# Hybrid decoder layer: memory keys and values multiplied as split three-term products instead of plain fp32 ones

## The chip, the cores and the metric

The kernel runs on one core of one Trainium2 chip. The metric is the device time of one execution in microseconds (us), as the median of several runs. The profile shows one execution, engine by engine: PE (TensorE, the matmuls), DVE (VectorE), ACT (ScalarE), POOL (GpSimd) and SP (SyncE, which here only issues transfers).

## The reference

One decoder layer on 256 tokens of width 1024: three token mixers side by side, merged by sigmoid gates, then an expert stage (32 experts, top 4). The change touches the third mixer, the cross-attention into 256 memory rows:

```python
h = rms_norm(x, norm_mix[l])
z = h @ w_in[l]
y_a = dilated_mixture_attention(...)      # three groups of queries, keys, values: aq, ak, av
y_b = rwkv7_time_mix(...)                 # the recurrent mixer
y_c = memory_cross_attention(z[..., OFF_CQ:OFF_GATE], rms_norm(mem, mem_norm[l]), w_mem_kv[l], ...)
# inside: k, v = jnp.split(mem_n @ w_mem_kv, 2, axis=-1)     256 x 1024 by 1024 x 1024, float32
x = x + merged @ w_out[l]
x = x + moe_ffn(rms_norm(x, norm_ffn[l]), ...)               # weights of 32 experts, 402.7 MB
```

## The kernel before, in words

The work is a hand-written list of stages, `ORDER`. Each engine walks through the list and does its own part of each stage; semaphores tie the parts together. On one engine everything stays in that order, so an engine that waits for one thing also holds back all that stands behind it. The stages around the change are, in order: `rz` 0 to 3 (the recurrent mixer's projections, 14 products named by number), `normm` (memory rows scaled and transposed), `kk_raw`, `lora` (12 small low-rank products), `kk` (head sums and a long chain on DVE), `ck` (memory keys), `bonus`, `tilde` (DVE and ACT only), `cv` (memory values), `tok` (many 64x64 turns), `cq` (memory queries), `L`, `ckq_T`, `attn_s`, then the gates, the inversion steps, the three attention groups and at the end `wo` and the experts.

A projection with weights from `w_in` is a split product. The weight is cut into quarters of 128x1024 numbers. For each quarter ACT writes a rounded copy, `w_hi` (function `high_parts`), DVE writes the rest, raw minus rounded, to `w_lo` (function `low_parts`), and PE makes three products of a faster number format (fp32r) per tile: hi by hi, hi by lo, lo by hi. There are four quarter buffers, so a quarter's copy waits until PE has used the quarter four before it. `quarters(stage)` says how many quarters a stage uses; `FIRST_QUARTER` numbers them. Each engine prepares quarters at fixed places of the list, some way ahead of PE, and a stage with whole-token projections prepares all its own quarters and three more before its own body:

```python
if n:
    low_parts(q + (n if st in ("cq", "aq", "ak", "av") else 1) + QUARTERS - 1)
```

The memory keys and values are the exception before the change: `memory_tiles` multiplies the transposed memory rows `memT` (the buffer `merged`) with the raw weights in plain fp32, which the trace records as two instructions for each product. Its weights, `mk` and `mv`, are loaded whole into three raw slots and are held there until the products are done.

Results of PE go to eight banks in rotation. `claim` takes the next bank and first waits until the result written there eight claims earlier has been read out. POOL takes squares and roots (`kksq_ready`, `rstd_ready`). The expert stage at the end streams the expert weights from memory.

Of the kernel before, what the change touches and what calls it, by code (L numbers as in the profile page):

```python
# [40 lines left out]
P = 128  # L41
# [66 lines left out]

def quarters(stage, arg):

    return {"rz": 4 if arg != 3 else 2, "cq": 4, "aq": 4, "ak": 4, "av": 4, "gates": 2}.get(stage, 0)


def weight_loads():

    lasts = {"ck": 5, "cv": 5, "gates": 3.3, "L": 2, "tok": 3, "attn_s": 3, "attn_t": 3, "inv_a": 1, "inv_b": 2, "seq": 2}  # L120
    out, free, held, now, q, after = {}, [-9.0] * RAW, [-1] * RAW, 0.0, 0, -1
    for i, (st, a) in enumerate(ORDER):
        names = {"rz": [("r", a, h) for h in range(2 if a != 3 else 1)], "ck": [("mk", 0, 0), ("mk", 0, 1)],
                 "cv": [("mv", 0, 0), ("mv", 0, 1)]}.get(st, [])
        if st in ("cq", "aq", "ak", "av"):
            names = [(st, a, 0), (st, a, 1)]
        if st == "gates":
            names = [("g", a[0], a[1])] + ([("wb", a[0], a[1] // 2)] if a[1] % 2 == 0 else [])
        takes = lasts.get(st, quarters(st, a))
        for n, name in enumerate(names):  # L130
            slot = free.index(min(free))
            after, held[slot] = max(after, held[slot]), -1
            if name[0] in PLAIN:
                out[name] = (None, slot, after)
                held[slot] = ORDER.index((st, (a[0], a[1] + 1))) if st == "gates" else i
                if st == "ck":
                    after = ORDER.index(("tilde", 0))
                free[slot] = now + takes * (2 if st == "gates" else 1)
            else:
                out[name] = (q, slot, after)  # L140
                free[slot] = now + 2 * n - 2
                q += 2
        now += takes
    return out


PLAIN = ("mk", "mv", "wb")
RAW = 3
QUARTERS = 4
FIRST_QUARTER = {o: sum(quarters(*p) for p in ORDER[:i]) for i, o in enumerate(ORDER)}  # L150
# [14 lines left out]
def build(nc, A, out):  # L165
    ctx = ExitStack()
    with ctx:
# [25 lines left out]
        gains = sb("gains", [P, 4, HD])  # L193
        x = sb("x", [P, NT, D])
        A1 = sb("A1", [P, 6, 1024])
        PY = sb("PY", [P, 4096])
        PP, yT = PY[:, 0:3072], PY[:, 3072:4096].rearrange("p (h t) -> p h t", t=T)
        merged = sb("merged", [P, KC, T])
# [250 lines left out]
        def _(pe):  # L449
# [59 lines left out]
                done(ins, kind)  # L509
                quarter_done[q] = (Filled(kind), ledger[(kind, tuple(idx))][1])  # L510

            def token_quarters(kind, idx, q0, halfway=None):

                tiles = [claim(kind, *idx, t) for t in range(NT)]
                for q in range(q0, q0 + 4):
                    pe.wait_ge(S("w_lo_ready"), q + 1)
                    hi, lo = part_quarter(w_hi, q), part_quarter(w_lo, q)
                    for t, bank in enumerate(tiles):
                        for k in range(2):
                            kc, ts_ = 2 * (q - q0) + k, slice(t * P, (t + 1) * P)  # L520
                            mm(bank[:, :], h_hi[:, kc, ts_], hi[:, k, :], start=(kc == 0), stop=False)  # L521
                            mm(bank[:, :], h_hi[:, kc, ts_], lo[:, k, :], start=False, stop=False)  # L522
                            ins = mm(bank[:, :], h_lo[:, kc, ts_], hi[:, k, :], start=False, stop=(kc == KC - 1))  # L523
# [28 lines left out]
            def memory_tiles(kind, weight):  # L552

                tiles = [claim(kind, t) for t in range(NT)]
                for h in range(2):
                    w = raw(pe, (weight, 0, h))
                    for t, bank in enumerate(tiles):
                        for k in range(4):
                            kc = 4 * h + k
                            ins = mm(bank[:, :], memT[:, kc, t * P:(t + 1) * P], w[:, k * W:(k + 1) * W],  # L560
                                     start=(kc == 0), stop=(kc == KC - 1))
                        if h:
                            done(ins, kind)

            def heads_turn(kind, srckind, src):
                for t in range(NT):
                    if srckind[0] == "A":
# [6 lines left out]
                    done(ins, kind)  # L574

            def ck(_):
                for t in range(NT):
                    for half in range(2):
                        drained(pe, "mT", t, half)
                memory_tiles("ck", "mk")  # L580

            def cv(_):
                memory_tiles("cv", "mv")

            def cq(_):
                token_quarters("cq", (), FIRST_QUARTER[("cq", 0)])
# [423 lines left out]
        def _(dve):  # L1010
# [75 lines left out]
            def normx(_):  # L1086
# [6 lines left out]
                low_parts(1)  # L1093
                for i in range(4):
                    ps = filled(dve, "hT", i % 2, i // 2)
                    dve.wait_ge(S("h_hi_ready"), i + 1)
# [5 lines left out]
                    drain(ins, "hT")  # L1102

            def normm(_):
                scaled("mem", memx, memx, "memn_ready", 2)
                turned("mT", "mem_norm", memT)

            dst_rz = [ch(r_), ch(k_), ch(v_), wag]

            def rz(i):  # L1110
                for c in range(quarters("rz", i)):
                    n = 4 * i + c
                    low_parts(n + QUARTERS)
                    ps = filled(dve, "rz", n)
                    dve.wait_ge(S("rz_scaled"), n + 1)
                    d = dst_rz[i][:, c, 1:T]
                    drain(stt(d, ps[:, 0:T - 1], vcol("r_mu", n), d, ALU.mult, ALU.add), "rz")

            def kk_raw(_):
                drained(dve, "rz", 13)  # L1120

                for p in range(PAIRS):
                    ins = ts(ch(kk)[:, p, :], ch(k_)[:, p, :], vcol("r_k_k", p), None, ALU.mult)
                    if p % 2:
                        ins.then_inc(S("kk_raw"), 1)

            def kkn(_):

# [248 lines left out]
            for st, arg in VECTOR_ORDER:  # L1377
# [6 lines left out]

                n, q = quarters(st, arg), FIRST_QUARTER[(st, arg)]
                if n:
                    low_parts(q + (n if st in ("cq", "aq", "ak", "av") else 1) + QUARTERS - 1)
                if st in stages:
                    stages[st](arg)
                if not n and st not in ("vec", "normx"):  # L1390
# [124 lines left out]
        def _(act):  # L1515
# [33 lines left out]
            def normx(_):  # L1549
# [8 lines left out]
                for i in range(4):  # L1558
                    ps = filled(act, "hT", i % 2, i // 2)
                    cols, chs, ts_ = half_of(i)  # L1560
                    for j in range(4):
                        c = chs.start + j
                        ins = a.activation(h_hi[:, c, ts_], ps[:, j * P:(j + 1) * P], ACT.Copy, scale=vcol("norm_mix", c))
                    ins.then_inc(S("h_hi_ready"), 1)

            def angle(_):
                act.wait_ge(S("mem_landed"), 16)
# [20 lines left out]
            def lora(_):  # L1588
                drained(act, "rz", 13)
                a.activation(wag[0:64, 0, :], wag[0:64, 0, :], ACT.Tanh).then_inc(S("wlo_ready"), 1)  # L1590
                a.activation(wag[:, 1, :], wag[:, 1, :], ACT.Sigmoid).then_inc(S("wlo_ready"), 1)
                for p in range(PAIRS):
                    ps = filled(act, "lw", p)
                    drain(a.activation(ch(sgw)[:, p, :], ps[:, 0:T], ACT.Sigmoid, bias=vcol("r_w0", p)), "lw")
# [134 lines left out]
            for i, (st, arg) in enumerate(ORDER):  # L1729
# [2 lines left out]

                n, q = quarters(st, arg), FIRST_QUARTER[(st, arg)]
                if n:
                    high_parts(q + (n if st in ("cq", "aq", "ak", "av") else 1) + QUARTERS - 1)
# [364 lines left out]
```

## Time and profile before

| | |
|---|---|
| median of 3 runs | 1393.3 us (1392.78 to 1394.08) |
| the profiled execution's own time | 1393.22 us |
| its span in the profile | 1391.4 us |
| PE busy | 1307.4 us, 94% |
| DVE, ACT, POOL busy | 489.4, 293.7, 69.5 us |

The profiled execution lies 0.08 us under the median, and 1.8 us of its time lie outside the span. Busy time of PE counts the time in which at least one matmul is under way; matmuls overlap, so their number times the length of one gives more. The distance between the starts of two matmuls says how fast PE works.

### The profile page before, as it was taken

What the parts mean: (1) busy time and instruction counts of PE and PEld (TensorE: products, weight loads), DVE (VectorE), ACT (ScalarE), POOL (GpSimd) and SP (SyncE); (2) the same over time, 40 slices, a digit from 0 to 9 for tenths busy, and PEclk for the clock granted to TensorE, in tenths of its full rate; (3) what the DMA queues carried; (4) which work ended last, traced back from release to release, by engine and by line L of the source; (5) the groups of instructions that cost most, each with busy time, mean ns of one, the idle gap of its engine ahead of it and who ended that gap; (6) DMA issues with size and microseconds to landing.
All of it is one profiled execution on the core that took longest, in us unless ns stands there. A gap on an engine that the chain in (4) does not pass through costs nothing.

```text
span 1391.4 us, 20336 instructions
## 1 busy us (share of the span) xinstructions
PE 1307.4 (94%) x8281; PEld 700.6 (50%) x8281; DVE 489.4 (35%) x898; ACT 293.7 (21%) x608; POOL 69.5 (5%) x114
## 2 busy tenths in 40 slices
PE   6999999999999999999999998989889898898988
PEld 6858988877896543343343333333334333342332
DVE  5566445656642333223223222322222232222322
ACT  6544335443521110011001000100001000000000
POOL 0011123312000000000000000000000000000000
PEclk9999999999999999999999999999999999999999
DMA  9333342432478899999999999999999999999996
GB/s 298 122 109 105 122 151 93 137 108 92 151 269 304 343 428 428 399 428 428 427 429 429 429 428 428 429 428 429 429 427 429 429 429 429 429 427 429 429 428 280
DMA packets 70084, 464.74 MB, mean 334 GB/s; under 512 B 6254, under 2 KB 26440, under 8 KB 45320
## 3 DMA queue, kind: packets, MB, share of 16 engines
q1 hardware_dynamic: 69508, 459.61, 80.7%
q10 hardware_dynamic: 516, 4.28, 0.8%
q8 instruction: 43, 0.70, 0.2%
q14 instruction: 17, 0.14, 0.0%
HBM read 462.83 MB, written 1.05 MB: 333 GB/s over the span
## 4 chain that ended last, share of the span: by engine, by line
PE 58%; DMA 36%; DVE 3%; ACT 1%; issue 1%; SPq 0%; POOL 0%; DVEq 0%; ACTq 0%
PE bank L926 17%; DMA ring<-in_exp_w 15%; DMA PY<-in_exp_w 10%; DMA A<-in_exp_w 10%; PE bank L949 7%; PE bank L608 3%; PE bank L796 3%; PE bank L898 3%; PE bank L521 2%; PE bank L522 2%; PE bank L523 2%; PE bank L506 2%; PE bank L886 2%; PE bank L507 2%; PE bank L508 2%; PE bank L806 2%
## 5 line engine op out<-in xcount | busy, mean ns | idle before, releaser
L926 PE MATMUL bank<-ring,merged 128*64 128x512 f32 x1504 | 334.7, 595 | 25.2 <-DMA ring<-in_exp_w 25.2
L926 PEld LDWEIGHTS bank<-ring,merged 128*64 128x64 f32 x1504 | 104.5, 137 | 249.5 <-issue 201.7
L1423 DVE TENSOR_TENSOR x<-x,bank 128x512 f32<-128x512 f32 x128 | 82.1, 683 | 388.9 <-PE bank L898 388.9
L1522 ACT ACTIVATE A<-bank 128x512 f32<-128x512 f32 x90 | 52.1, 597 | 471.0 <-PE bank L926 447.2
L1030 DVE TENSOR_TENSOR w_lo<-ring,w_hi 128x1024 fp32r<-128x1024 f32 x78 | 95.9, 1243 | 90.6 <-ACT w_hi L1522 90.6
L949 PE MATMUL bank<-ring,gains 128*64 128x512 f32 x480 | 109.6, 598 | 0.0
L1417 DVE TENSOR_TENSOR merged<-bank,ffn_gain 128x512 f32<-128x512 f32 x34 | 23.4, 688 | 212.9 <-PE bank L886 212.9
L1522 ACT ACTIVATE w_hi<-ring 128x1024 fp32r<-128x1024 f32 x78 | 81.2, 1059 | 79.4 <-PE bank L523 41.9
L506 PE MATMUL bank<-h_hi,w_hi 128*128 128x256 f32 x304 | 90.1, 296 | 1.8 <-DVE h_lo L1100 1.5
L508 PE MATMUL bank<-h_hi,w_lo 128*128 128x256 f32 x304 | 85.9, 283 | 0.0
L507 PE MATMUL bank<-h_lo,w_hi 128*128 128x256 f32 x304 | 85.9, 283 | 0.0
L1522 ACT ACTIVATE const<-bank 128x512 f32<-128x512 f32 (+1 forms) x65 | 31.8, 489 | 219.5 <-PE bank L941 106.1
L949 PE MATMUL bank<-ring,A 128*64 128x512 f32 x288 | 67.8, 601 | 7.7 <-DMA ring<-in_exp_w 4.7
L898 PE MATMUL bank<-const 64*128 64x512 f32 x256 | 72.3, 641 | 0.0
L886 PEld LDWEIGHTS bank<-const,xn 128*128 128x128 f32 x544 | 63.3, 192 | 13.8 <-issue 13.8
L886 PE MATMUL bank<-const,xn 128*128 128x128 f32 x544 | 67.8, 278 | 0.7 <-DVE const L1346 0.7
L926 PE MATMUL bank<-PY,merged 128*64 128x512 f32 x256 | 58.2, 596 | 7.5 <-DMA PY<-in_exp_w 7.5
L521 PE MATMUL bank<-w_hi,h_hi 128*128 128x512 f32 x160 | 63.9, 400 | 0.0
L926 PE MATMUL bank<-A,merged 128*64 128x512 f32 x256 | 58.0, 594 | 5.5 <-DMA A<-in_exp_w 5.4
L523 PE MATMUL bank<-w_hi,h_lo 128*128 128x512 f32 x160 | 62.4, 390 | 0.0
L522 PE MATMUL bank<-w_lo,h_hi 128*128 128x512 f32 x160 | 62.3, 390 | 0.0
L949 PEld LDWEIGHTS bank<-ring,gains 128*64 128x64 f32 x480 | 31.8, 136 | 55.7 <-issue 53.9
(271 smaller groups left out, 1467.6 us busy)
## 6 DMA issues: line engine op xcount, KB each, us to landing
ring<-in_exp_w SPq DMA_DIRECT2D x142, 2048.0 KB, 32.9
PY<-in_exp_w SPq DMA_DIRECT2D x23, 2048.0 KB, 33.9
A<-in_exp_w SPq DMA_DIRECT2D x23, 2048.0 KB, 34.0
ring<-in_w_in SPq DMA_DIRECT2D x39, 1024.0 KB, 5.2
ring<-in_w_branch SPq DMA_DIRECT2D x6, 1024.0 KB, 4.9
ring<-in_w_mem_kv SPq DMA_DIRECT2D x4, 1024.0 KB, 5.3
EA<-in_exp_w ACTq DMA_DIRECT2D x2, 2048.0 KB, 10.6
EA<-in_exp_w SPq DMA_DIRECT2D x2, 2048.0 KB, 12.9
```

The costliest lines, as they stand in the source:

```text
L506: mm(bank[:, 0:T], hi[:, kc, :], h_hi[:, kc, :], start=(kc == 0), stop=False)
L507: mm(bank[:, 0:T], hi[:, kc, :], h_lo[:, kc, :], start=False, stop=False)
L508: ins = mm(bank[:, 0:T], lo[:, kc, :], h_hi[:, kc, :], start=False, stop=(kc == KC - 1))
L521: mm(bank[:, :], h_hi[:, kc, ts_], hi[:, k, :], start=(kc == 0), stop=False)
L522: mm(bank[:, :], h_hi[:, kc, ts_], lo[:, k, :], start=False, stop=False)
L523: ins = mm(bank[:, :], h_lo[:, kc, ts_], hi[:, k, :], start=False, stop=(kc == KC - 1))
L886: ins = mm(bank[:, kc % 4 * 2 * CAP:(kc % 4 + 1) * 2 * CAP], xn[:, t, kc * P:(kc + 1) * P], G[:, t, :], start=(t == 0), stop=(t == NT - 1))
L898: mm((C0, C1)[half][:, :], GTw[s, t * P:(t + 1) * P], ysb[s, :], start=True, stop=True).then_inc(S("c_filled"), 1)
L926: ins = mm(bank[hs, :], xgT[:, j // 2, kc, j % 2 * CAP:(j % 2 + 1) * CAP], w[:, row * 2 * D + c * W:row * 2 * D + (c + 1) * W], start=(kc ...
L949: ins = mm(YB[hs, :], actT[j % 2][:, (2 * c + s) * CAP:(2 * c + s + 1) * CAP], w[:, c * D + half * W:c * D + (half + 1) * W], start=(s + c ...
L1030: tt(part_quarter(w_lo, q), raw_quarter(dve, q), part_quarter(w_hi, q).bitcast(F32), ALU.subtract).then_inc(S("w_lo_ready"), 1)
L1522: return a.activation(o, i, ACT.Copy)
```

## The change: what it does

- `ck` and `cv` become split products with four quarters each (numbers 14 to 21; all later quarters move up by eight). `memory_tiles` is gone, `token_quarters` takes the rows to multiply as an argument.
- Memory rows are split too. In stage `lora` ACT copies `memT` rounded into `mem_hi` (four pieces of 128x512), behind its two functions on the low-rank inputs and ahead of the read-outs of the low-rank products; then it prepares quarters up to 17. At the end of `kk_raw` DVE subtracts into `mem_lo` (four pieces) and prepares quarters up to 17.
- The scaling of the memory rows (`scaled`) moves from `normm` to the end of `rz` 2, so that it stands ahead of PE's transposes.
- The raw slots no longer hold memory weights until they are used. A new buffer pair lies where `PY` will lie later.

```diff
-    return {"rz": 4 if arg != 3 else 2, "cq": 4, "aq": 4, ...}.get(stage, 0)
+    return {"rz": 4 if arg != 3 else 2, "ck": 4, "cv": 4, "cq": 4, "aq": 4, ...}.get(stage, 0)
...
-PLAIN = ("mk", "mv", "wb")
+PLAIN = ("wb",)
...
+            mem_hi, mem_lo = part("mem_hi", [P, KC, T]), part("mem_lo", [P, KC, T])
...
-            def token_quarters(kind, idx, q0, halfway=None):
+            def token_quarters(kind, idx, q0, halfway=None, rows=(h_hi, h_lo)):
...
             def ck(_):
-                for t in range(NT):
-                    for half in range(2):
-                        drained(pe, "mT", t, half)
-                memory_tiles("ck", "mk")
+                pe.wait_ge(S("mem_lo_ready"), 2 * NT)
+                token_quarters("ck", (), FIRST_QUARTER[("ck", 0)], rows=(mem_hi, mem_lo))
 
             def cv(_):
-                memory_tiles("cv", "mv")
+                token_quarters("cv", (), FIRST_QUARTER[("cv", 0)], rows=(mem_hi, mem_lo))
...
             def normm(_):
-                scaled("mem", memx, memx, "memn_ready", 2)
                 turned("mT", "mem_norm", memT)
...
+                if i == 2:
+                    scaled("mem", memx, memx, "memn_ready", 2)
...
+                for t in range(NT):
+                    for half in range(2):
+                        cols = (slice(None), slice(4 * half, 4 * half + 4), slice(t * P, (t + 1) * P))
+                        dve.wait_ge(S("token_hi_ready"), 5 + 2 * t + half)
+                        tt(mem_lo[cols], memT[cols], mem_hi[cols].bitcast(F32), ALU.subtract).then_inc(S("mem_lo_ready"), 1)
+                low_parts(FIRST_QUARTER[("ck", 0)] + QUARTERS)
...
-                    low_parts(q + (n if st in ("cq", "aq", "ak", "av") else 1) + QUARTERS - 1)
+                    low_parts(q + (n if st in ("ck", "cv", "cq", "aq", "ak", "av") else 1) + QUARTERS - 1)
...
+                for t in range(NT):
+                    for half in range(2):
+                        cols = (slice(None), slice(4 * half, 4 * half + 4), slice(t * P, (t + 1) * P))
+                        drained(act, "mT", t, half)
+                        copy(mem_hi[cols], memT[cols]).then_inc(S("token_hi_ready"), 1)
+                high_parts(FIRST_QUARTER[("ck", 0)] + QUARTERS)
```

On ACT, where stage `lora` goes over from the low-rank inputs (`ring<-ring`) to the read-outs of the low-rank products (`EA<-bank`), there stood before:

```order
L1590 ACTIVATE ring<-ring 64x256
L1591 ACT_TABLE_LOAD
L1591 ACTIVATE ring<-ring 128x256
L1594 ACTIVATE EA<-bank,vecT 128x256
L1596 ACTIVATE EA<-bank,vecT 128x256
```

In the changed kernel there stands (line numbers are its own):

```order
L1582 ACTIVATE ring<-ring 64x256
L1583 ACT_TABLE_LOAD
L1583 ACTIVATE ring<-ring 128x256
L1514 ACTIVATE mem_hi<-merged 128x4x128 x4
L1514 ACTIVATE w_hi<-ring 128x1024
L1592 ACTIVATE EA<-bank,vecT 128x256
```

Five instructions now stand ahead of the first read-out: the four memory copies and the copy of quarter 17.

On DVE, from the end of the chain of stage `kk` (its last row writes what the `bonus` product reads) over the key norms of `ck` (`A<-bank,rst,gains`), the read-out of `bonus` (`ring<-bank,ring`) and the five operations of `tilde` to the next quarters, there stood before:

```order
L1147 SCALAR_TENSOR_TENSOR EA<-ring,vecT 128x256 x4
L1171 SCALAR_TENSOR_TENSOR A<-bank,rst,gains 128x128 x8
L1154 TENSOR_TENSOR ring<-bank,ring 128x512 x2
L1159 SCALAR_TENSOR_TENSOR ring<-EA 128x1024
L1160 TENSOR_TENSOR EA<-EA 128x1024
L1161 TENSOR_TENSOR EA<-EA,ring 128x1024
L1162 TENSOR_TENSOR ring<-ring 128x1024
L1163 TENSOR_TENSOR ring<-ring,EA 128x1024
L1030 TENSOR_TENSOR w_lo<-ring,w_hi 128x1024 x7
```

In the changed kernel, for the same stretch:

```order
L1139 SCALAR_TENSOR_TENSOR EA<-ring,vecT 128x256 x4
L1016 TENSOR_TENSOR w_lo<-ring,w_hi 128x1024 x3
L1163 SCALAR_TENSOR_TENSOR A<-bank,rst,gains 128x128 x8
L1146 TENSOR_TENSOR ring<-bank,ring 128x512 x2
L1151 SCALAR_TENSOR_TENSOR ring<-EA 128x1024
L1152 TENSOR_TENSOR EA<-EA 128x1024
L1153 TENSOR_TENSOR EA<-EA,ring 128x1024
L1154 TENSOR_TENSOR ring<-ring 128x1024
L1155 TENSOR_TENSOR ring<-ring,EA 128x1024
L1016 TENSOR_TENSOR w_lo<-ring,w_hi 128x1024 x8
```

Three quarters (18 to 20, the first three of `cv`) now stand ahead of the key norms. Quarter 21, the last of `cv`, is the first of the eight behind `tilde`.

## Rows read from the trace of the kernel before

**Rows 1.** The page: span, PE's busy time, the DMA engines' busy tenths in 40 slices.

```profile
span 1391.4 us, 20336 instructions
...
PE 1307.4 (94%) x8281; PEld 700.6 (50%) x8281; DVE 489.4 (35%) x898; ACT 293.7 (21%) x608; POOL 69.5 (5%) x114
...
DMA  9333342432478899999999999999999999999996
```

**Rows 2.** What PE waited for, 0 to 420 us: total, times, longest (us).

```profile
PE bank L737 <- ACT A L1522: 4.1, 3, 2.0
...
PE bank L482 <- DVE A L1073: 1.8, 1, 1.8
```

**Rows 3.** SP in order of time: the first five pieces of expert weights (start, us).

```profile
434.90 2.55 SPq L1951 DMA_DIRECT2D ring<-in_exp_w  x5
```

**Rows 4.** PE in order of time, 57 to 112 us: start, length, line, operation, count [idle before].

```profile
58.77 3.40 PE L482 MATMUL bank<-const,A 128*128 128x128 f32 x16 [1.81 <-DVE A L1073]
62.10 5.31 PE L550 MATMUL bank<-ring,EA 64*128 64x256 f32 x24
67.24 1.88 PE L596 MATMUL bank<-EA,const 128*128 128x512 f32 x4
68.96 13.90 PE L560 MATMUL bank<-ring,merged 128*128 128x512 f32 x32
82.69 1.88 PE L601 MATMUL bank<-EA,const 128*128 128x512 f32 x4
...
98.23 3.95 PE L608 MATMUL bank<-const,ring 64*64 64x64 f32 x128
...
103.98 0.50 PE L521 MATMUL bank<-w_hi,h_hi 128*128 128x512 f32 x1
...
111.61 0.39 PE L521 MATMUL bank<-w_hi,h_hi 128*128 128x512 f32 x1
```

**Rows 5.** Busy time by stretch, granted TensorE clock third from the end (1.00 is 2.4 GHz).

```profile
59.00:62.00 3.00, 3.00 (x16) 2.77 (x14) 2.41 (x4) 1.90 (x3) 0.00 (x0) 0.52 0.00 0
62.00:63.00 1.00, 1.00 (x6) 0.57 (x5) 0.84 (x3) 0.00 (x0) 0.00 (x0) 0.74 0.00 0
```

**Rows 6.** ACT in order of time, columns as in rows 4.

```profile
60.51 0.42 ACT L1591 ACTIVATE ring<-ring 128x256 f32<-128x256 f32 x1
63.02 0.47 ACT L1594 ACTIVATE EA<-bank,vecT 128x256 f32<-128x256 f32 x1 [2.10 <-PE bank L550]
...
71.83 1.15 ACT L1616 ACTIVATE EA<-EA 128x512 f32<-128x512 f32 x2
...
98.84 1.99 ACT L1522 ACTIVATE w_hi<-ring 128x1024 fp32r<-128x1024 f32 x2
```

**Rows 7.** DVE in order of time, columns as in rows 4.

```profile
57.57 0.48 DVE L1117 SCALAR_TENSOR_TENSOR ring<-bank,vecT,ring 128x255 f32<-128x255 f32 x1 [2.39 <-ACT ring L1586]
57.97 1.41 DVE L1073 TENSOR_SCALAR A<-A,rst 128x1024 f32<-128x1024 f32 x2
...
68.30 0.69 DVE L1131 TENSOR_SCALAR EA<-bank 128x512 f32<-128x512 f32 x1 [3.57 <-PE bank L596]
...
78.49 1.67 DVE L1147 SCALAR_TENSOR_TENSOR EA<-ring,vecT 128x256 f32<-128x256 f32 x4
...
85.51 1.13 DVE L1171 SCALAR_TENSOR_TENSOR A<-bank,rst,gains 128x128 f32<-128x128 f32 x4 [2.26 <-POOL rst L1828]
86.55 1.28 DVE L1154 TENSOR_TENSOR ring<-bank,ring 128x512 f32<-128x512 f32 x2
87.75 1.22 DVE L1159 SCALAR_TENSOR_TENSOR ring<-EA 128x1024 f32<-128x1024 f32 x1
...
99.92 2.36 DVE L1030 TENSOR_TENSOR w_lo<-ring,w_hi 128x1024 fp32r<-128x1024 f32 x2 [6.29 <-ACT w_hi L1522]
```

**Rows 8.** POOL in order of time: its difference of two 128x1024 arrays in stage kk.

```profile
72.27 2.35 POOL L1850 TENSOR_TENSOR EA<-EA 128x1024 f32<-128x1024 f32 x1 [6.42 <-DVE EA L1135]
```

**Rows 9.** Line L1140 alone, DVE: shortest, median, longest (ns); first and last start.

```profile
L1140 DVE TENSOR_TENSOR EA<-EA x2: 679/1680/2680, 72.5 to 75.1; 128x512 f32<-128x512 f32 x2
```

More of the change, by code:

```diff
@@ L109, in quarters @@
 def quarters(stage, arg):
-    return {"rz": 4 if arg != 3 else 2, "cq": 4, "aq": 4, "ak": 4, "av": 4, "gates": 2}.get(stage, 0)
+    return {"rz": 4 if arg != 3 else 2, "ck": 4, "cv": 4, "cq": 4, "aq": 4, "ak": 4, "av": 4, "gates": 2}.get(stage, 0)
 def weight_loads():
-    lasts = {"ck": 5, "cv": 5, "gates": 3.3, "L": 2, "tok": 3, "attn_s": 3, "attn_t": 3, "inv_a": 1, "inv_b": 2, "seq": 2}
+    lasts = {"gates": 3.3, "L": 2, "tok": 3, "attn_s": 3, "attn_t": 3, "inv_a": 1, "inv_b": 2, "seq": 2}
     out, free, held, now, q, after = {}, [-9.0] * RAW, [-1] * RAW, 0.0, 0, -1
@@ L135, in weight_loads @@
                 held[slot] = ORDER.index((st, (a[0], a[1] + 1))) if st == "gates" else i
-                if st == "ck":
-                    after = ORDER.index(("tilde", 0))
                 free[slot] = now + takes * (2 if st == "gates" else 1)
@@ L195, in build @@
         A1 = sb("A1", [P, 6, 1024])
+        with ExitStack() as until_experts:
+            mem_hi, mem_lo = part("mem_hi", [P, KC, T]), part("mem_lo", [P, KC, T])
         PY = sb("PY", [P, 4096])
@@ L510, in channel_quarter @@
                 quarter_done[q] = (Filled(kind), ledger[(kind, tuple(idx))][1])
-            def token_quarters(kind, idx, q0, halfway=None):
+            def token_quarters(kind, idx, q0, halfway=None, rows=(h_hi, h_lo)):
+                t_hi, t_lo = rows
                 tiles = [claim(kind, *idx, t) for t in range(NT)]
@@ L520, in token_quarters @@
                             kc, ts_ = 2 * (q - q0) + k, slice(t * P, (t + 1) * P)
-                            mm(bank[:, :], h_hi[:, kc, ts_], hi[:, k, :], start=(kc == 0), stop=False)
-                            mm(bank[:, :], h_hi[:, kc, ts_], lo[:, k, :], start=False, stop=False)
-                            ins = mm(bank[:, :], h_lo[:, kc, ts_], hi[:, k, :], start=False, stop=(kc == KC - 1))
+                            mm(bank[:, :], t_hi[:, kc, ts_], hi[:, k, :], start=(kc == 0), stop=False)
+                            mm(bank[:, :], t_hi[:, kc, ts_], lo[:, k, :], start=False, stop=False)
+                            ins = mm(bank[:, :], t_lo[:, kc, ts_], hi[:, k, :], start=False, stop=(kc == KC - 1))
                         if q == q0 + 3:
@@ L550, in lora @@
                         done(mm(claim(kind, p)[:, 0:T], lhs, rhs, start=True, stop=True), kind)
[L552 to L563, printed above, removed]
             def heads_turn(kind, srckind, src):
@@ L1095, in normx @@
                     ps = filled(dve, "hT", i % 2, i // 2)
-                    dve.wait_ge(S("h_hi_ready"), i + 1)
+                    dve.wait_ge(S("token_hi_ready"), i + 1)
                     cols, chs, ts_ = half_of(i)
@@ L1563, in normx @@
                         ins = a.activation(h_hi[:, c, ts_], ps[:, j * P:(j + 1) * P], ACT.Copy, scale=vcol("norm_mix", c))
-                    ins.then_inc(S("h_hi_ready"), 1)
+                    ins.then_inc(S("token_hi_ready"), 1)
             def angle(_):
@@ L1734, in _ @@
                 if n:
-                    high_parts(q + (n if st in ("cq", "aq", "ak", "av") else 1) + QUARTERS - 1)
+                    high_parts(q + (n if st in ("ck", "cv", "cq", "aq", "ak", "av") else 1) + QUARTERS - 1)
                 if st in stages:
```

## The prediction, made before the changed kernel was run

> **What bounds the kernel now.** I read the page first. PE is busy 94% of the span, and the DMA engines stand at 9 tenths from the middle of the second third to the end [rows 1]: the expert stage streams weights that can't start before the mixers give buffers free. The first expert pieces are issued at 434.9 us [rows 3]. Up to there the question is what PE waits for, so I read its waits next: in 420 us the largest entries are 4.1 and 1.8 us [rows 2]. PE is the chain of the mixers, and what reaches `cq` earlier or later on PE moves the start of the expert stream by the same amount, and with it the end. So the whole change can be costed by one number: when PE starts `cq`, now 103.98 [rows 4]. The reader is to see in rows 4 that ahead of it PE never stops from 58.77 on.
>
> **What PE gains.** `ck` takes 13.9 us in plain fp32 (32 records, two for each of 16 products); `cv` stands between `bonus` (82.69 and 1.88 long) and 98.23 and takes about as long [rows 4]. A split stage has 48 matmuls of 128x512. In `cq` the 33rd start after 103.98 is at 111.61, 0.23 us each [rows 4]: 48 make 11.0, a quarter of twelve 2.75. Each stage saves 2.9, both 5.8.
>
> The transposes of the memory rows begin 1.81 us late, waiting for the scaling [rows 4]. Scaled in `rz` 2 they can start at 57.0 and end by 60.4 even at their old pace. But the low-rank products then wait for ACT's second function, which ends at 60.93 [rows 6]. They start at 61.0, not 62.1: 1.1 gained of 1.8. The scaling takes 1.41 of DVE, which idles 2.39 ahead of each late `rz` product [rows 7]: hidden there, and 1.4 on PE if it were not.
>
> **What is added, and where it lies.** ACT: four copies of 128x512 and one of 128x1024 stand ahead of the read-outs. Two of 128x1024 take 1.99 [rows 6], so a whole one is 1.0, a half one 0.5: 3.0 together. From 60.93 that gives 64.0 for the first read-out, against 63.02 [rows 6]. The first eight of the twelve low-rank products need no read-out of their own; the last four and the two head sums behind them do, so ACT's lateness comes back to PE if PE is not late itself.
>
> Clock: after PE's 1.8 us of idleness its granted clock stood at 0.5 (1.2 GHz) from 59.0 to 62.5 [rows 5], so about 3.5 us at half speed, 1.75 lost. In the new kernel PE is idle for about 2 us ahead of the low-rank products instead (transposes over at about 59, ACT at 60.93). I take the same dip there: the products last 5.2 + 1.75 and end at 68.0, the head sums (1.88 [rows 4]) at 69.9, where they ended at 69.1. Without the dip PE is held by the read-outs (64.0 plus five to six of 0.4 each) and the sums end at 68.2. These are the two bounds of this step: 69.9 taken, 68.2 the other.
>
> DVE's chain of `kk` starts when the first head sum is there (68.30) and ends at 80.16 [rows 7], on which `bonus` waits. Taken: 0.75 later, 80.9. Its other bound: ACT's roots only 1.0 later (first one at 73.5 from 72.5 [rows 6]), and the long operation of the pair L1140 gone. That one took 2680 ns where its twin took 679, and it lay beside POOL's difference from 72.27 to 74.62 [rows 8, 9]. If DVE reaches it after POOL is done, 73.5 + 1.4 + 4.35 (75.81 to 80.16 [rows 7]) gives 79.2. The Trainium skill (SBUF — State Buffer, "SBUF: two separate sides") states that DVE and GpSimd share a port pair as an exclusive lock, which a DVE operation with two SBUF inputs cannot get while a GpSimd operation that reads SBUF holds it; the trace's 2680 ns agree. By that rule the four new subtractions for `mem_lo`, two SBUF inputs each, would lose up to 1.1 us to POOL's squares of `kk_raw`; by the shorter row nothing. DVE idles from 64.73 to 68.30 [rows 7]. With the scaling (1.41) gone from ahead of it and the transposes not at half clock, that idleness starts at about 62.4; four subtractions of 0.68 and quarter 17 (1.2) end at 66.3, or at 67.7 with the loss and some wait for the last copy. The first head sum comes at 67.3 to 69.0. Both readings cost nothing, or 0.4 at most.
>
> **The new wait.** PE runs `ck` from 69.9 to 80.9, `bonus` to 82.8, `cv` from there. Its fourth quarter is due after three of 2.75: 91.1. What does that quarter, 21, wait for? On DVE it stands behind `tilde` (the order of DVE above). From 80.9: three quarters 18 to 20 at 1.18 (2.36 for two [rows 7]), 3.55; two key norms at 1.04 to 1.13, 2.2; read-out of `bonus` 1.2; the five operations of `tilde`, each as long as a quarter's (1.22 [rows 7]), 5.9; quarter 21, 1.2. Sum 14.05, so it is ready at 94.95. PE stands idle 3.85 us in the middle of `cv`. Queued behind it on PE are the rest of `cv`, `tok` and `cq`. ACT's copy of quarter 21 stands behind the squares of `ck` (about 1.1 after 80.9) and three exponentials, about 1.0 each as a copy of that width is [rows 6]: done by 86.1, so it is not the last. The transfers are not either: the memory weights no longer wait for a product, only for their slots' quarters, and that of quarter 21 can start while `rz` 3 runs.
>
> From 94.95: a quarter 2.75, `tok` 5.75 (98.23 to 103.98 [rows 4]), which makes 103.45: 0.5 earlier than 103.98. Then the clock: an idle stretch twice as long as the one that was followed by the dip will be followed by one too, 0 to 1.75 us; half of the dip may pass in the idleness itself, so I take 0.9. Sum for the taken bounds: 103.98 - 0.5 + 0.9 = 104.4, 0.4 later. Other bound (68.2, 79.2): quarter due at 89.5, ready at 93.2, `cq` at 101.7 plus 0.9, 1.4 earlier. With the profiled time of 1393.22 the two give 1393.6 and 1391.8 (1.8 outside the span in both); the run shown lies 0.08 under the median, so nothing is added. I put the likeliest at 1393.3, near the bound with the dip, since rows 5 show one. In short: 5.8 + 1.1 us are gained on PE, and nearly all of it is given back as idleness, since DVE became the chain from the head sums to `tilde`.
>
> Costed at nothing: quarters 14 to 16 in `rz` 3 (DVE idles the 2.39 per product of [rows 7] and needs 1.2, and ACT, which it waits for, needs 1.0; if not covered, up to 1.2 each on PE); quarters 22 to 28 ahead of or in `cq`, where seven stood before, from 99.92 on [rows 7], without a wait on PE (not covered, 1.2 each); the expert stage, untouched.
>
> **The rivals.**
> Full gain: DVE keeps up, quarter 21 is in time. Then PE reaches `tok` at 93.9 (or 92.3) just as `tilde` ends, and `cq` at 99.6 (or 98.0): 4.4 to 6.0 us earlier, 1387.2 to 1388.8. For it speaks only that in the old kernel `tilde` was over at 87.75 + 5.9 = 93.65, 4.6 ahead of `tok` [rows 4, 7]; against it the order on DVE. Partly so (a wait under 1.6 us with its dip) it still is over 0.2%.
> Slower by the clock: PE idles twice, and if the granted clock stays at half through the last quarter and `tok`, 8.5 us more are lost, 1393.2 - 0.5 + 8.5 = 1401.2. It decides from 3.3 us of loss on, nearly two dips as long as the one of rows 5. Against it: that dip ended 3.7 us after work began again at 58.77 [rows 4, 5]. The Trainium skill (TensorE: Matmul & The Clock Gate, Part 1) states that the engine runs at 1.2 GHz unless it has been busy, and that gaps bring it back to that; rows 5 agree. This is the rule that speaks against trading fp32 work for idleness.
> No effect at the end: the expert stream sets the end and starts by something else than PE's progress. Then 1393.2, no change.
>
> **How the numbers follow.** About 2.8 us (0.2%) are what a measurement of this kernel can tell from no change. The wait in `cv` eats the gain, net within that: 0.58. Full or half of the gain: 0.24. Slower by the clock or a longer wait: 0.12. No effect: 0.06. The range leaves out the full gain below 1389 and the long clock loss above 1396.5; its bounds hold the cases 1391.8 and 1393.6 with 2.8 us for the unmeasured parts of a half gain, and 2.9 for a dip that costs its whole 1.75 with a wait 1.1 longer.
>
> **What would show it.** In the changed profile: `ck` and `cv` at 0.227 us a matmul; transposes with no wait ahead and a gap of 2 us behind; ACT's first read-out at 64.0; PE waiting 3 to 4 us in `cv` for the subtraction of quarter 21, with the five operations of `tilde` just ahead of it on DVE; a clock under 1.00 around 95; `cq` starting between 101.5 and 105; the first expert piece displaced by the same amount. I am wrong if there is no wait in `cv`, or if `cq`'s shift does not reappear at 434.9 and at the end.

## The result and the profile after

| | before | after |
|---|---|---|
| median of 18 runs each | 1393.6 us (1391.71 to 1394.7) | 1397.55 us (1393.94 to 1400.59) |
| ratio, with its 95% interval | | 1.0027 [1.002, 1.0034] |
| profiled execution, its span | 1393.22, 1391.4 us | 1398.5, 1396.7 us |

The change makes the kernel 4 us slower; the execution profiled lies another 0.95 us above the median. The 4 us are outside the predicted range (1389.0 to 1396.5), and on the side to which I gave 0.12. The new kernel also scatters: 6.7 us between its runs, where before had 3.0, and the time follows the mean granted clock of a run. Its runs at a mean of 0.998 or more took 1393.9 to 1396.1 us, those at 0.993 or less 1399.8 to 1400.6.

The page of the profile after, span and engines; PE's busy time is the same as before to 0.4 us, and its weight loads (PEld) rose by 7 [rows 1]:

```profile
span 1396.7 us, 20439 instructions
...
PE 1307.0 (94%) x8313; PEld 707.9 (51%) x8313; DVE 501.3 (36%) x910; ACT 304.0 (22%) x620; POOL 73.1 (5%) x114
```

So 5.8 us of fp32 work were taken away and PE is not less busy: something stretched. PE in order of time, for comparison with [rows 4]:

```profile
56.61 1.91 PE L482 MATMUL bank<-const,A 128*128 128x128 f32 x16
...
60.84 8.98 PE L551 MATMUL bank<-ring,EA 64*128 64x256 f32 x24 [2.32 <-issue]
69.62 2.79 PE L582 MATMUL bank<-EA,const 128*128 128x512 f32 x4
...
98.86 0.80 PE L522 MATMUL bank<-w_hi,mem_hi 128*128 128x512 f32 x1 [4.88 <-DVE w_lo L1016]
...
103.35 3.95 PE L594 MATMUL bank<-const,ring 64*64 64x64 f32 x128
...
109.09 0.50 PE L522 MATMUL bank<-w_hi,h_hi 128*128 128x512 f32 x1
```

Three things stand here. The transposes start without a wait and take 1.91 us, at full clock. The low-rank products behind the new 2.32 us gap take 8.98 us instead of 5.31, and the head sums 2.79 instead of 1.88. In `cv` PE waits 4.88 us for the subtraction of quarter 21. `cq` starts at 109.09, 5.1 us later than the 103.98 of before. The same distance is there at the first expert pieces, on SP at 439.83 us instead of 434.90 [rows 3]:

```profile
439.83 2.83 SPq L1949 DMA_DIRECT2D ring<-in_exp_w  x5
```

and at the end (spans 1396.7 and 1391.4). What PE waited for in the first 480 us (in all, times, longest), against [rows 2]; the wait of 1.8 for the scaling is gone, these two are new:

```profile
PE bank L522 <- DVE w_lo L1016: 4.9, 1, 4.9
...
PE bank L551 <- issue: 2.3, 1, 2.3
```

Busy time by stretch in the kernel after, as in [rows 5]: the stretch, its length, busy time and number of instructions of PE, of its weight loads, of DVE, ACT and POOL, then the granted clock, third from the end:

```profile
61.40:71.60 10.20, 10.20 (x25) 4.78 (x24) 5.10 (x7) 8.09 (x17) 1.96 (x2) 0.51 0.32 103
98.90:102.10 3.20, 3.20 (x8) 2.52 (x9) 3.20 (x3) 0.27 (x1) 0.00 (x0) 0.50 0.60 182
```

PE works at half clock for 10.2 us behind the first gap, nearly three times as long as the 3.5 us behind the old gap, and again for 3.2 us behind the wait in `cv`.

DVE from the end of the chain of `kk` to the quarters behind `tilde`, against [rows 7]:

```profile
83.43 3.49 DVE L1016 TENSOR_TENSOR w_lo<-ring,w_hi 128x1024 fp32r<-128x1024 f32 x3
88.21 1.13 DVE L1163 SCALAR_TENSOR_TENSOR A<-bank,rst,gains 128x128 f32<-128x128 f32 x4 [1.29 <-POOL rst L1826]
...
90.60 1.28 DVE L1146 TENSOR_TENSOR ring<-bank,ring 128x512 f32<-128x512 f32 x2
...
96.46 1.22 DVE L1155 TENSOR_TENSOR ring<-ring,EA 128x1024 f32<-128x1024 f32 x1
97.59 4.62 DVE L1016 TENSOR_TENSOR w_lo<-ring,w_hi 128x1024 fp32r<-128x1024 f32 x4
```

The order is the one that I had read, with quarter 21 the first of the four at 97.59. New is a wait of 1.29 us for POOL's root of the norms. POOL at that time:

```profile
83.52 3.46 POOL L1824 TENSOR_SCALAR ssq<-ssq 128x4 f32<-128x4 f32 x1 [5.55 <-ACT ajunk L1534]
87.06 1.02 POOL L1826 TENSOR_TENSOR rst<-ssq,negh 128x4 f32<-128x4 f32 x1
88.17 0.20 POOL L1824 TENSOR_SCALAR ssq<-ssq 128x4 f32<-128x4 f32 x1
```

An operation on four numbers in each partition takes 3.46 us, and its twin 0.20. The long one (83.52 to 86.98) lies over DVE's three subtractions (83.43 to 86.92) and ends with them.

### The profile page after: what moved, and what is told of

It reads as the page before. It is cut to its first block, busy times and chain, and to the rows that moved or that the text cites. A ratio compares the mean times of both kernels' runs of the same rounds, so it can differ in the third digit from the quotient of the medians.

```text
span 1396.7 us, 20439 instructions
## 1 busy us (share of the span) xinstructions
PE 1307.0 (94%) x8313; PEld 707.9 (51%) x8313; DVE 501.3 (36%) x910; ACT 304.0 (22%) x620; POOL 73.1 (5%) x114
## 4 chain that ended last, share of the span: by engine, by line
PE 57%; DMA 36%; DVE 3%; ACT 2%; issue 1%; POOL 1%; SPq 0%; DVEq 0%; ACTq 0%
PE bank L912 17%; DMA ring<-in_exp_w 15%; DMA PY<-in_exp_w 10%; DMA A<-in_exp_w 10%; PE bank L935 7%; PE bank L594 3%; PE bank L782 3%; PE bank L884 3%; PE bank L522 3%; PE bank L523 3%; PE bank L524 3%; PE bank L506 2%; PE bank L872 2%; PE bank L507 2%; PE bank L508 2%; PE bank L792 2%
## 5 line engine op out<-in xcount | busy, mean ns | idle before, releaser
L1016 DVE TENSOR_TENSOR w_lo<-ring,w_hi 128x1024 fp32r<-128x1024 f32 x86 | 105.4, 1240 | 91.5 <-ACT w_hi L1514 91.4
L1514 ACT ACTIVATE w_hi<-ring 128x1024 fp32r<-128x1024 f32 x86 | 89.7, 1058 | 86.3 <-PE bank L524 50.0
L935 PE MATMUL bank<-ring,A 128*64 128x512 f32 x288 | 67.8, 601 | 7.7 <-DMA ring<-in_exp_w 4.7
L872 PEld LDWEIGHTS bank<-const,xn 128*128 128x128 f32 x544 | 63.3, 192 | 13.8 <-issue 13.8
L872 PE MATMUL bank<-const,xn 128*128 128x128 f32 x544 | 67.8, 278 | 0.7 <-DVE const L1338 0.7
```

The costliest lines, as they stand in the source:

```text
L872: ins = mm(bank[:, kc % 4 * 2 * CAP:(kc % 4 + 1) * 2 * CAP], xn[:, t, kc * P:(kc + 1) * P], G[:, t, :], start=(t == 0), stop=(t == NT - 1))
L935: ins = mm(YB[hs, :], actT[j % 2][:, (2 * c + s) * CAP:(2 * c + s + 1) * CAP], w[:, c * D + half * W:c * D + (half + 1) * W], start=(s + c ...
L1016: tt(part_quarter(w_lo, q), raw_quarter(dve, q), part_quarter(w_hi, q).bitcast(F32), ALU.subtract).then_inc(S("w_lo_ready"), 1)
L1514: return a.activation(o, i, ACT.Copy)
```

## The theories

*Mine after the result.* Two idle gaps, each followed by half clock (a "dip" below), and a DVE chain that is made longer by both the clock and POOL. The miss against my 104.4 for `cq` is 4.7 us in this execution: 2.5 because the first half-speed stretch was 10.2 us long, not 3.5; 1.3 for DVE's wait on POOL; 0.8 in the last quarter and `tok` (98.86 to 109.09 is 10.2, where I had 9.4).
*Rivals.* That the split work itself doesn't pay here (more transfers, more weight loads), so that the gain is missing with the gaps gone too; and that the wait for quarter 21 alone is the loss, the clock being noise.

The spare matmuls in the experiments are products of resident numbers into a bank which the real product overwrites; they only keep PE busy. The experiments fall into three groups with runs of before of their own: e1 to e4 (median 1393.85 us), e5 to e8 (1393.87) and e9 to e11 (1394.29). "+" and "-" below are against these. A trace shows one execution, and which dips it has differs from one execution to the next.

## The experiments

**e1: the old kernel with the early scaling alone.**

```diff
             def normm(_):
-                scaled("mem", memx, memx, "memn_ready", 2)
...
+                if i == 2:
+                    scaled("mem", memx, memx, "memn_ready", 2)
```

> The kernel before with one part of the change alone: the memory rows are scaled at the end of rz 2. Clock theory: PE's idle gap moves from ahead of the transposes to ahead of the low-rank products, the half-speed stretch then lies on those products and lasts as long as in the changed kernel, so products and head sums take about 4.6 us more than at full clock; against 1.25 us of earlier start the kernel is about 3 us slower than before (1396.5). Schedule theory (the wait for quarter 21 is the whole loss, the clock costs the same as before): 1.1 us faster, 1392.5.

Measured: 1395.3 us (1392.98 to 1398.78, 11 runs), ratio 1.0013 [1.0004, 1.0022], +1.5: slower, as the clock theory says, but by half of the 3 us that it expected. The execution profiled took 1398.2 us, 2.9 above the median. PE and the clock of e1:

```profile
61.02 9.08 PE L550 MATMUL bank<-ring,EA 64*128 64x256 f32 x24 [2.32 <-issue]
69.89 2.69 PE L596 MATMUL bank<-EA,const 128*128 128x512 f32 x4
```

```profile
61.30:71.50 10.20, 10.20 (x26) 4.54 (x24) 0.97 (x1) 5.86 (x13) 1.86 (x2) 0.50 0.00 0
```

The stretch of 10.2 us is here without any split product and with hardly a DVE operation in it. It comes with the gap that the early scaling moves: from ahead of the transposes (1.81 us, [rows 4]) to ahead of the low-rank products (2.32 us). In this kernel, starting the transposes earlier by itself costs time.

**e2, e3, e4: the changed kernel with the first gap filled, with quarter 21 early, and with both.** e2:

```diff
+                first = claim("lw", 0)
+                for _ in range(18):
+                    mm(first[:, 0:T], h_hi[:, 0, 0:P], h_hi[:, 0, :], start=True, stop=True)
...
-                        done(mm(claim(kind, p)[:, 0:T], lhs, rhs, start=True, stop=True), kind)
+                        bank = first if (kind, p) == ("lw", 0) else claim(kind, p)
+                        done(mm(bank[:, 0:T], lhs, rhs, start=True, stop=True), kind)
```

e3, so that DVE's order becomes quarters 18 to 20, `bonus`, quarter 21, `tilde`, key norms:

```diff
+_i = VECTOR_ORDER.index(("ck", 0))
+VECTOR_ORDER[_i:_i + 3] = [("split", ("ck", 0)), ("bonus", 0), ("tilde", 0), ("ck", 0)]
...
+                low_parts(FIRST_QUARTER[("cv", 0)] + QUARTERS)
```

e4 has both edits. e3's order also takes the key norms, and with them the wait for POOL, from ahead of quarter 21.

> The changed kernel with 18 spare matmuls (128x256 split format, about 2.2 us, results overwritten) in PE's gap ahead of the low-rank products, so that PE never idles there. Clock theory: no half-speed stretch, low-rank products 5.3 us in place of 9.0, head sums 1.9 in place of 2.8, DVE's chain starts 3.5 to 4 us earlier; the wait for quarter 21 stays (4 to 5 us). About 3.5 us faster than the changed kernel, 1394. Schedule theory: the clock there is hidden behind ACT's read-outs and nothing changes, 1397.5.

> The changed kernel with another order on DVE: bonus read-out, quarter 21, tilde, and only then the two key norms. Nothing else moved. Schedule theory: PE's wait of 4.9 us in cv goes to under 0.5 and the half-speed stretch behind it (1.7 us) too: 6.5 us faster, 1391. Clock theory says the same for the second gap but leaves the loss on the low-rank products (4.6 us), so 1391 and not below; if the wait merely moves to tok or to the key bank, under 3 us are gained (over 1394.5).

> The filled gap and the new DVE order together. If both prices are real and add up, 3.5 and 6.5 us off the changed kernel: about 1387.5, 6 us faster than the kernel before, which is what the PE arithmetic of the split products alone promises (5.8 and 1.1). If they overlap (DVE remains the chain), about 1391.

| | median (range), runs | ratio |
|---|---|---|
| e2 | 1396.38 (1394.48 to 1397.89), 11 | 1.0021 [1.0012, 1.003] |
| e3 | 1391.49 (1387.27 to 1393.83), 12 | 0.9979 [0.997, 0.9988] |
| e4 | 1388.26 (1387.06 to 1388.59), 5 | 0.996 [0.9947, 0.9973] |

PE of e2, then its clock around the wait in `cv`:

```profile
60.79 5.30 PE L555 MATMUL bank<-ring,EA 64*128 64x256 f32 x24 [0.18 <-issue]
65.92 1.88 PE L586 MATMUL bank<-EA,const 128*128 128x512 f32 x4
...
94.24 0.80 PE L522 MATMUL bank<-w_hi,mem_hi 128*128 128x512 f32 x1 [4.88 <-DVE w_lo L1020]
```

```profile
93.40:100.90 7.50, 6.66 (x48) 5.05 (x50) 4.19 (x4) 1.19 (x2) 0.00 (x0) 0.56 0.75 251
```

With PE kept busy the low-rank products take 5.30 us at full clock and the head sums end at 67.8: everything up to `cv` is 4.6 us earlier than after. But the wait in `cv` is 4.88 us as ever, since it stands on DVE's chain, which moved along, and the half clock there now lasts from 93.2 to 100.1, some 6 us of it with PE at work, instead of 3.2. A further dip stands at 356 us, where after has none. The median gains only about 1.4 (+2.5 from +3.9), where 3.5 were expected, and the intervals of the two ratios overlap: the first gap filled alone is not shown to be faster than after.

In e3 the wait in `cv` is gone, though the first dip is as long as in after (61.3 to 71.5 us). That is worth 6.3 us (-2.4 from +3.9), and 8.1 with the first gap filled (e2 to e4): the wait of 4.9, the dip behind it and, in e2, the one at 356. e4 shows what the change can give. PE of e4 where `tok` starts, 11.3 us earlier than in the kernel after (103.35); its first expert pieces on SP; and its clock over the first 430 us:

```profile
92.02 3.95 PE L601 MATMUL bank<-const,ring 64*64 64x64 f32 x128
```

```profile
428.44 2.61 SPq L1957 DMA_DIRECT2D ring<-in_exp_w  x5
```

```profile
0.00:430.00 430.00, 406.84 (x3993) 360.17 (x3994) 247.78 (x412) 205.39 (x447) 71.43 (x109) 1.00 0.46 152
```

It is 5.6 us faster than before, near the 5.8 us that the split stages save on PE. The rival "the split work doesn't pay" falls, and so does "only the wait": with the wait gone, filling the first gap gave another 3.2 us (e3 to e4). These are five executions of e4, from 1387.06 to 1388.59; the two fastest of e3's twelve, 1387.27 and 1388.11, with the highest mean clock (0.999), are among them in time. That agrees with a loss that only executions with the dip have.

**e6, e7: the old kernel with its gap filled; the same with the early scaling.** e6 puts 14 spare matmuls ahead of the memory transposes, e7 is e1 with the 18 of e2:

```diff
+                first = claim(kind, 0, 0)
+                for _ in range(14):
+                    mm(first[:, 0:T], h_hi[:, 0, 0:P], h_hi[:, 0, :], start=True, stop=True)
...
-                    bank = claim(kind, t, half)
+                    bank = first if t + half == 0 else claim(kind, t, half)
```

> Control: the kernel before with 14 spare matmuls in its own gap of 1.8 us ahead of the transposes. Clock theory: its dip (3.5 us at half speed in the profile) goes, 1.5 us faster, 1392.2. Otherwise 1393.7.

> The kernel before with the early scaling alone and 18 spare matmuls in the gap ahead of the low-rank products. Clock theory: this is what I had counted for the early scaling, 1.3 us earlier low-rank products and no dip: 1392.0 to 1392.5, against 1395.3 for the early scaling without the spare matmuls. If the early scaling itself costs something on DVE or ACT, it stays above 1394.

Measured: e6 1394.67 us (1391.67 to 1395.85, 11 runs), 1.0006 [0.9997, 1.0015]; e7 1393.57 us (1391.85 to 1395.08, 11 runs), 0.9995 [0.9986, 1.0004]. Neither reaches what was expected (1392.2, and 1392.0 to 1392.5), and neither is told from before. The clock of e6 where its gap was, and 300 us later, where PE has a gap of 2 us of its own at 352:

```profile
59.00:62.50 3.50, 3.08 (x27) 2.64 (x25) 3.41 (x7) 3.03 (x4) 0.00 (x0) 1.00 0.00 0
354.75:358.25 3.50, 3.50 (x12) 2.88 (x12) 2.68 (x7) 1.74 (x9) 0.00 (x0) 0.55 0.60 209
```

The dip is gone at 59 and stands at 355, at a gap that the profile of before shows too, without a dip. The same gap has a dip of 3.3 to 3.5 us in the traces of e2, e5, e7, e8 and e9, and none in those of after, e1, e3, e4 and e10. So one filled gap may only hand the dip on, and a gap of 2 us is a chance of a dip, not a certain one. e7 against e1 (-1.8 us) agrees with the clock as e1's loss, though the two intervals just touch.

**e11: the old kernel with both of these gaps filled.** As e6, and for the last attention group:

```diff
+                early = claim("sc", g, 0, 0) if g == NG - 1 else None
+                if early is not None:
+                    for _ in range(14):
+                        mm(early[:, 0:T], h_hi[:, 0, 0:P], h_hi[:, 0, :], start=True, stop=True)
...
-                    bank = claim("sc", g, t, part)
+                    bank = early if early is not None and t + part == 0 else claim("sc", g, t, part)
```

> The kernel before with spare matmuls in its gap ahead of the memory transposes and in its gap of about 2 us at 352 us (scores of the third attention group). With the first filled alone the half-speed stretch turned up at 355 us instead and the time stayed (1394.7). Clock theory: with both filled there is no half-speed stretch, granted clock 1.000 in most executions, 1392.2. If the spare matmuls themselves cost time, it stays at 1394 or above.

Measured: 1392.8 us (1390.93 to 1394.61, 11 runs), 0.9993 [0.9984, 1.0003]. Its clock at both places:

```profile
55.00:65.00 10.00, 9.58 (x66) 7.18 (x66) 6.20 (x12) 6.91 (x14) 2.12 (x2) 1.00 0.00 0
350.00:360.00 10.00, 9.82 (x71) 9.23 (x70) 6.83 (x13) 5.22 (x21) 1.09 (x4) 1.00 0.33 105
```

No dip in this execution, which was 3.4 us shorter than the median of before's runs; but the median is only 1.5 lower, and the interval holds 1. The expected 1392.2 is missed by 0.6. What filling both gaps gains in the old kernel is about 1.5 us, and not told from nothing; e4's -5.6 is therefore not a matter of the clock alone.

**e8: the changed kernel with the scaling back in `normm`.**

```diff
             def normm(_):
+                scaled("mem", memx, memx, "memn_ready", 2)
...
-                if i == 2:
-                    scaled("mem", memx, memx, "memn_ready", 2)
```

> The changed kernel with the scaling of the memory rows moved back to where it was, all else kept: the gap lies ahead of the transposes again. Clock theory: the dip falls on the transposes and ends sooner, the low-rank products and head sums lose little; first head sum at about 69 in place of 71.5, so 2 to 2.5 us faster than the changed kernel, about 1395.3, with the wait for quarter 21 unchanged. Schedule theory: a later start of everything by 1.1, 1398.6.

Measured: 1397.41 us (1396.46 to 1398.97, 8 runs), 1.0026 [1.0015, 1.0036]: no better than after. The expectation missed. Its clock at the old gap and behind the wait in `cv`:

```profile
59.00:63.90 4.90, 4.55 (x22) 3.63 (x22) 4.32 (x9) 4.64 (x9) 0.00 (x0) 0.65 0.00 0
94.00:100.60 6.60, 4.16 (x10) 3.28 (x11) 5.79 (x6) 0.60 (x1) 0.00 (x0) 0.50 0.43 139
```

The first dip is short again (59.9 to 63.3), as in before, and `tok` starts 1.9 us earlier than in after. Half clock at the wait lasts longer (93.8 to 100.8, 4.4 us of it with PE at work, 3.2 in after), and a third dip stands at 357 us: the score products take 4.53 us there, 2.86 in after. In this execution, the slowest of the eight, the first expert pieces are issued at 439.50 us, only 0.3 earlier than in after. What is won at the first gap is lost at the later ones.

**e10, e5: the changed kernel with the wait in `cv` filled, alone and together with e2's edit.**

```diff
+                    if kind == "cv" and q == q0 + 3:
+                        early.append(claim("vt", 0))
+                        for _ in range(34):
+                            mm(early[0][:, 0:T], h_hi[:, 0, 0:P], h_hi[:, 0, :], start=True, stop=True)
...
-                        bank = claim(kind, half)
+                        bank = early[0] if (kind, half) == ("vt", 0) else claim(kind, half)
```

> The changed kernel, DVE's order untouched, spare matmuls in both of PE's gaps: 18 ahead of the low-rank products, 34 (4.1 us) ahead of the last quarter of cv. The wait for quarter 21 stays, only the clock is kept up. Clock theory: the difference to the kernel with the first gap filled (1396.4) is the price of the second half-speed stretch, 2.5 to 3.4 us: about 1393.2, which is also 1388.3 plus a wait of 4.9. If only the wait counts: 1396.4 as before.

> The changed kernel with spare matmuls only in the second gap (34, ahead of the last quarter of cv), the first gap open. Clock theory: the long half-speed stretch on the low-rank products stays, the one behind the second gap goes: between the changed kernel (1397.5) and both gaps filled (1394.9), about 1396.5. If the second stretch is free, 1397.5.

Measured: e5 1394.92 us (1394.18 to 1396.5, 11 runs), 1.0008 [0.9999, 1.0017]; e10 1397.15 us (1395.4 to 1399.84, 9 runs), 1.0024 [1.0014, 1.0034]. PE of e5, in `cv` and in `tok`, and where `cq` starts:

```profile
94.30 0.50 PE L526 MATMUL bank<-w_hi,mem_hi 128*128 128x512 f32 x1 [0.82 <-DVE w_lo L1025]
...
104.18 0.73 PE L603 MATMUL bank<-const,EA 64*64 64x64 f32 x17 [1.54 <-issue]
104.85 0.50 PE L526 MATMUL bank<-w_hi,h_hi 128*128 128x512 f32 x1
```

PE of e11, the old kernel with its gaps filled, where `cq` starts:

```profile
102.62 0.50 PE L524 MATMUL bank<-w_hi,h_hi 128*128 128x512 f32 x1
```

The first gap in e10, and the clock behind it in stretches of 1 us (busy time here of PE alone):

```profile
61.52 8.11 PE L558 MATMUL bank<-ring,EA 64*128 64x256 f32 x24 [2.48 <-ACT ring L1590]
```

```profile
62.00:63.00 1.00, 1.00 (x7) 0.98 0.00 0
63.00:64.00 1.00, 1.00 (x5) 0.50 0.00 0
...
68.00:69.00 1.00, 1.00 (x5) 0.50 0.81 117
69.00:70.00 1.00, 1.00 (x3) 0.60 1.01 369
```

Against the kernel after, the four kernels give: nothing filled +3.9, the first gap +2.5, the second +2.9, both +1.0. Filling one gap alone isn't told from after: the intervals overlap, and e10's 1397.15 lies between what the two theories expected. Filling both is. So the half clock at both places together is worth about 3 us. e5 took 1394.9 where 1393.2 was expected, and its interval just holds 1. 1.54 us of it, in `tok`, are no part of the changed kernel; what they are stays open, and so is whether the spare matmuls cause them. Still PE's wait for quarter 21 takes back the whole gain without any help of the clock: neither e5's trace nor e11's has half clock ahead of `cq`, and e5 starts it 2.2 us later, or 0.7 without the 1.54, though 5.8 us of work are gone. The executions with a mean clock of 1.000 agree: five of e5 took 1394.2 to 1395.1 us, thirteen of before, in the three groups, 1391.4 to 1393.5.

e10's first dip lies on the same products as after's, behind a gap about as long (2.48 us), and lasted from 62.9 to 69.6, 6.7 us where it was 10.2.

**e9: as e2, and DVE's order such that POOL gets its turn.** Two quarters, the read-out of `bonus`, the third quarter, then the norms:

```diff
+_i = VECTOR_ORDER.index(("ck", 0))
+VECTOR_ORDER[_i:_i + 2] = [("two", ("ck", 0)), ("bonus", 0), ("ck", 0)]
...
+                if st == "two":
+                    stage_no[0] = ORDER.index(arg)
+                    low_parts(FIRST_QUARTER[("cv", 0)] + 2)
+                    continue
```

> The kernel with the first gap filled (18 spare matmuls), and on DVE the read-out of bonus between the second and the third of the three quarters ahead of the key norms. That read-out takes one input from a PSUM bank, so it leaves a moment in which GpSimd can read. Port theory: GpSimd's step on four numbers per row, 3.46 us long beside the three subtractions and 0.2 elsewhere, becomes about 2.4 us or less and the norms no longer wait 1.3 us for it; PE's wait for quarter 21 goes from 4.9 to about 3.6, the time from 1396.4 to about 1395. Rival: GpSimd was slow for a reason of its own and the wait stays at 4.9, the time at 1396.4.

Measured: 1394.57 us (1391.09 to 1395.4, 11 runs), 1.0002 [0.9993, 1.0011], against e2's 1.0021. POOL, DVE and PE of e9:

```profile
79.51 2.33 POOL L1835 TENSOR_SCALAR ssq<-ssq 128x4 f32<-128x4 f32 x1 [5.54 <-ACT ajunk L1545]
...
83.02 1.14 POOL L1835 TENSOR_SCALAR ssq<-ssq 128x4 f32<-128x4 f32 x1
```

```profile
81.69 1.28 DVE L1153 TENSOR_TENSOR ring<-bank,ring 128x512 f32<-128x512 f32 x2
82.89 1.21 DVE L1023 TENSOR_TENSOR w_lo<-ring,w_hi 128x1024 fp32r<-128x1024 f32 x1
84.03 1.12 DVE L1170 SCALAR_TENSOR_TENSOR A<-bank,rst,gains 128x128 f32<-128x128 f32 x4
```

```profile
93.47 0.52 PE L525 MATMUL bank<-w_hi,mem_hi 128*128 128x512 f32 x1 [3.49 <-DVE w_lo L1023]
```

POOL's four numbers start with DVE's two subtractions (79.42 to 81.77) and come free at 81.84, just when DVE turns to a read-out whose one input lies in a bank. Their twin, 0.20 us in after, now starts beside the third subtraction (82.89 to 84.10), takes 1.14 us and ends with it. Beside three, two and one subtractions the operation takes 3.46, 2.33 and 1.14 us. DVE no longer waits for the norms' roots ahead of the first norm, the same work is done sooner by 1.4 us, and PE's wait falls from 4.88 to 3.49. The 1.29 us in the kernel after are therefore the three subtractions holding POOL off, not something slow on POOL. The median is 1.8 us lower than e2's; not all of it need be POOL, since half clock at the wait lasted 3.4 us in e9's trace (93.8 to 97.2) and 6.9 in e2's.

## Why the prediction was wrong

**What held.** The place that carries the time: `cq` late by 5.1, the first expert pieces by 4.9, the span by 5.3. The split stage: behind its first product, `ck` starts one every 0.23 us from 72.48 to 83.26. The transposes without a wait, the gap of 2.3 us behind them, and ACT's first read-out at 63.68 (64.0 predicted), in the kernel after:

```profile
60.65 2.17 ACT L1514 ACTIVATE mem_hi<-merged 128x512 fp32r<-128x512 f32 x4
62.73 1.04 ACT L1514 ACTIVATE w_hi<-ring 128x1024 fp32r<-128x1024 f32 x1
63.68 0.45 ACT L1592 ACTIVATE EA<-bank,vecT 128x256 f32<-128x256 f32 x1
```

And the new wait: PE in `cv` for quarter 21, behind the five operations of `tilde` on DVE, 4.88 us where I had 3.85.

**The step that failed: "I take the same dip there."** I priced the half clock behind the new gap with the 1.75 us of the old one [rows 5], as if the dip were a property of the gap. It lasted 10.2 us in the execution profiled instead of 3.5, and the products and sums behind it took 11.6 us instead of 7.0: 4.6 lost, 2.9 more than taken. The head sums ended at 72.4, not 69.9, and DVE's chain, which hangs on them, at 83.5, not 80.9. e1 shows the long stretch without the rest of the change, e2 shows it gone with PE kept busy, e3 to e4 prices it at 3.2 us of the median, against the 1.75 of my sum. The kernel after's own executions agree: the two with the highest mean clock (0.999) took 1393.9 and 1394.5 us, close to the 1393.3 that I put as likeliest. Why it was longer stays open. Behind the gap PE did transposes in before and e8 (3.4 us) and low-rank products of 64 rows in after, e1 and e3 (10.2 us); but in e10, with the same products, it was 6.7. The gap was a little longer too (1.81 us ahead of the transposes, 2.32 to 2.48 ahead of the products). Neither was tried by itself.

**A term that was missing: POOL in the sum of 14.05.** I had the norms at 2.2 us and didn't ask what they wait for. POOL's first operation took 3.46 us beside DVE's three subtractions, which the change had put there: 1.3 more (e9). I had weighed the very rule at `mem_lo`, where it cost nothing, and not here. The Trainium skill (SBUF — State Buffer, "SBUF: two separate sides") states that the port pair shared by DVE and GpSimd goes to one of them at a time; the 3.46 us agree, and the 2680 ns of [rows 9] are the same thing the other way round.

**A term that was too small: the second dip, 0.9.** It was 3.2 us long in this execution, so 1.6 us are lost; the last quarter and `tok` took 10.24 us against the 9.4 of my sum, so 0.8 more. In e2 and e8 half clock at the same wait lasted about 7 us, part of it while PE still stood.

**The bound "held by the read-outs, 68.2"** was off too: without the dip (e2) the products take 5.30 us and the sums end at 67.8, 0.4 earlier: 7.0 us for both, as in before, so ACT's lateness cost PE nothing. Nor do the DMA engines stand at 9 tenths only from the middle of the second third: in [rows 1] they do from slice 15 of 40 on, at its start. No number hangs on that.

**The rivals.** "Slower by the clock or a longer wait" is what came, with the clock lost mostly at the first gap, where I had looked at the second: clock and wait together passed its threshold. I gave it 0.12 because the only dip of the trace of before was short. The Trainium skill (TensorE: Matmul & The Clock Gate, Part 1) states that gaps bring the engine back to 1.2 GHz; here gaps of 1.8 to 2.5 us were followed by it at some places and in some executions. That was the warning to weigh more: I traded fp32 work, which keeps PE busy, for two gaps. "Full gain" is no fiction: it needed quarter 21 ahead of `tilde` and no gap ahead of the low-rank products, and e4 then reached 1388.26, inside the 1387.2 to 1388.8 that I gave it.

## What to carry to other kernels

When work is taken off the busiest engine, follow the helper engines' order up to the next thing that it needs: here one subtraction behind five long operations cost 6 to 8 us, and moving it ahead turned a loss of 4 us into a gain of 2.4 (with the first gap filled too, of 5.6). Moving a gap of TensorE is not free even when the gap stays about as long: price the clock behind it by several executions, as one profile shows one length of a dip and the same products had 6.7 and 10.2 us, and look at which other gaps may take it over. And ask of each small operation on GpSimd what DVE runs beside it.

## What was not expected of the hardware

- Half clock (0.50 granted, the lower of the two levels) behind gaps of PE of about 2 us lasted 3.3 to 3.5 us, 6.7 or 10.2 us, and at the 4.9 us wait 3.4 to 7 us. It is not the same in every execution: the runs of the kernel after went from 1393.9 us (mean clock 0.999) to 1400.6 (0.992).
- The effects of the gaps do not add. With the first dip gone or short the one at the wait was longer (e2, e8, but not e9), or a dip appeared 300 us later at a gap that is harmless in before (e2, e5 to e9). e4, whose trace has no dip, had 1.5 us between its five executions; e11, whose trace has none either, 3.7 between eleven.
- Three subtractions of DVE back to back, 3.49 us, kept an operation of GpSimd on four numbers per partition waiting to their end (3.46 us; 2.33 beside two, 1.14 beside one, 0.20 alone); a read-out with one input in a bank let it through.
